# Convolution taps between score blocks, finished two tiles at a time, and the scores of both heads issued together

## The diff under test

1. `maxima` takes a list `between`: behind the maxima of each query block of pairs 0 to 2 now come 2, 2, 2 and 3 taps (`TAPS_S`). `TAPS` is set anew. Of the 124 taps of a layer, 54 stood in the list `TAPS`, 24 in `TAPS_TAIL` and 46 in the last stretch; now 68 stand in `TAPS`, 27 between the score blocks, 24 in `TAPS_TAIL` and 5 in the last stretch.
2. Taps are taken from two tiles at a time (0 and 1, then 2 and 3) where before they went round all open ones. The last tap of each tile signals by itself, and the column sums of tiles 0 and 1 wait for those two alone.
3. Both heads' scores of a query block are issued one right behind the other, ahead of an even step of the product; before, one was issued ahead of each step. Where there is an output step, it stands ahead of the odd step.

```diff
--- before.py
+++ after.py
@@ -115,7 +115,7 @@
            pt_ps=2 * QB * CT, pt_ready=2 * QB * CT, o_ps=CT, o_free=CT,
            ss_ps=CT, nms_ready=CT, exps_ready=CT, rdens_ready=CT, pts_ps=CT, pts_ready=2 * CT, os_ps=CT, os_ready=CT,
            ost_ps=CT, o_done=2 * CT, hist=16, hist_zero=1,
-           conv_done=1, c_sum=1, c_mean=1, c_cent=CT, c_sq=CT, c_var=1, c_sd=1, c_norm=CT, cz=CT, z_sq=CT, z_var=1, z_sd=1,
+           conv_done=CT, c_sum=1, c_mean=1, c_cent=CT, c_sq=CT, c_var=1, c_sd=1, c_norm=CT, cz=CT, z_sq=CT, z_var=1, z_sd=1,
            p_sq=1, p_var=1, p_sd=1, t_sq=1, t_var=1, t_sd=1, m_f=2 * CT, m_hi=2 * CT, m_lo=2 * CT,
            gm_act=4 * KT, ln_sum=4, ln_mean=4, ln_cent=8, ln_acc=2, sq_half=1, ln_sq=8, ln_var=2, ln_rest=2, ln_sd=2,
            sub_pool=2 * (KT - KS), a_hi=FT, a_lo=FT, vec_used=1)
@@ -865,7 +865,10 @@
                     ins = nc.vector.tensor_scalar(yp, up, tap, vec[:, V_CB + c:V_CB + c + 1], ALU.mult, ALU.add)
                 else:
                     ins = nc.vector.scalar_tensor_tensor(out=yp, in0=up, scalar=tap, in1=yp, op0=ALU.mult, op1=ALU.add)
-                tap_step[c] = st.of(ins)
+                if w < CW - 1:
+                    tap_step[c] = st.of(ins)
+                else:
+                    ins.then_inc(s["conv_done"], 1)
 
             def conv_taps(n, tiles):
 
@@ -873,7 +876,7 @@
                     open_ = [c for c in range(tiles) if tap_at[c] < CW]
                     if not open_:
                         return
-                    conv_tap(min(open_, key=lambda c: tap_step[c]))
+                    conv_tap(min((c for c in open_ if c // 2 == open_[0] // 2), key=lambda c: tap_step[c]))
 
             def conv_sample(l, c):
 
@@ -966,7 +969,7 @@
                 st.link(nc.vector.tensor_tensor(zswap[:], zswap[:], rope[:, 1, :], ALU.mult))
                 nc.vector.tensor_tensor(qk[:, j * CT + p, :], zcos[:], zswap[:], ALU.add).then_inc(s["rope_done"], 1)
 
-            def maxima(l, p):
+            def maxima(l, p, between=(0, 0, 0, 0)):
 
                 for q in range(QB):
                     w = (q + 1) * P
@@ -980,6 +983,7 @@
                     two = slice(2 * q, 2 * q + 2)
                     dve.wait_ge(s["s_free"], nth(l, "s_free", p * 2 * QB + 2 * q + 1))
                     nc.vector.tensor_scalar(nm8[p % 2][:, two], mx8[p % 2][:, two], -SCALE, None, ALU.mult).then_inc(s["nm_ready"], 1)
+                    conv_taps(between[q], CT)
 
             def denominators(l, p):
 
@@ -1051,7 +1055,7 @@
                     p, j = divmod(w - QKV0 - 3, 3)
                     if p >= 0:
                         if j == 0:
-                            maxima(l, p)
+                            maxima(l, p, TAPS_S)
                         elif j == 1:
                             denominators(l, p)
                         else:
@@ -1077,8 +1081,6 @@
                 sample_denominators(l, 2)
                 sample_maxima(l, 3)
                 conv_taps(CT * CW, CT)
-                st.wait(st.n)
-                dve.sem_inc(s["conv_done"], 1)
                 sample_denominators(l, 3)
                 dve.wait_ge(s["c_mean"], l + 1)
                 for c in range(CT):
@@ -1434,8 +1436,10 @@
                     if p < 0:
                         return
                     if j == 0:
-                        score_piece(l, p, k)
-                        if p and k % 2:
+                        if k % 2 == 0:
+                            score_piece(l, p, k)
+                            score_piece(l, p, k + 1)
+                        elif p:
                             output_step(l, p - 1, k // 2)
                     elif j == 1:
                         if k in (1, 2):
@@ -1492,8 +1496,10 @@
                 ins.then_inc(s["p_var"], 1)
                 pe.wait_ge(s["pt_ready"], nth(l, "pt_ready", 2 * QB * CT - 1))
                 pe.wait_ge(s["o_free"], nth(l, "o_free", CT - 1))
-                pe.wait_ge(s["conv_done"], l + 1)
-                column_sums(y, CONV_STAT, range(CT)).then_inc(s["c_sum"], 1)
+                for c in (0, 2):
+                    pe.wait_ge(s["conv_done"], nth(l, "conv_done", c + 1))
+                    ins = column_sums(y, CONV_STAT, range(c, c + 2), c == 0, c == 2)
+                ins.then_inc(s["c_sum"], 1)
                 sample_outputs(l, 2)
                 sample_back(l, 2)
                 pe.wait_ge(s["c_mean"], l + 1)
@@ -1582,7 +1588,8 @@
                 norm_last(l, 1, (0,), (3,))
 
 
-TAPS = [0, 0, 0, 5, 6, 5, 6, 5, 4, 4, 3, 0, 3, 2, 0, 3, 3, 0, 3, 2]
+TAPS = [0, 0, 0, 5, 5, 5, 5, 5, 3, 2, 0, 0, 5, 7, 0, 5, 9, 0, 5, 7]
+TAPS_S = [2, 2, 2, 3]
 TAPS_TAIL = [8, 8, 8]
```

## What the kernel has to compute

```python
def _mixer(h, pos, w_in, conv_w, conv_b, ...):
    z = h @ w_in
    q, k, v, g = jnp.split(z, [D_ATTN, 2 * D_ATTN, 3 * D_ATTN], axis=-1)
    q = _rope(...) * (HEAD_DIM ** -0.5)
    k = _rope(...)
    o = _dilated_attention_prompt(q, k, v)      # or with the caches, for the samples
    ga, gb = jnp.split(g, 2, axis=-1)
    u = ga * jax.nn.sigmoid(gb)
    u_hist = jnp.pad(u, ((0, 0), (CONV_HIST, 0), (0, 0)))
    cz = jax.nn.silu(_layernorm(_dwconv_causal(u_hist, conv_w, conv_b), conv_ln_g, conv_ln_b))
    merged = jnp.concatenate([_rmsnorm(o, beta_attn), _rmsnorm(cz, beta_conv)], axis=-1) @ w_out
    return merged, k, v, u_hist[:, -CONV_HIST:]
```

## Baseline

| what | value |
|---|---|
| median time | 1753.76 us |
| profiled execution | time 1753.72 us, span 1751.8 us |
| PE (TensorE matmul) | 1555.4 us busy, 89% of the span |
| DVE (VectorE) | 808.9 us busy, 46% |
| ACT (ScalarE) | 576.9 us busy, 33% |
| convolution taps, L867 | 240 instructions, 163.0 us busy, 743 ns each |
| score matmuls, L1297 | 128 records, 56.4 us busy, 564 ns each |
| chain that ended last, by engine | PE 81%, DVE 12%, ACT 4% |
| mean granted TensorE clock | 0.929 of full speed |

### Profiler output for the unedited kernel

One profiled execution on the slowest core, in us unless ns is written; L12 is line 12 of the kernel. 1 busy time (PEld: TensorE's weight loads), 2 busy tenths in 40 slices (PEclk: granted clock), 3 DMA queues, 4 the chain that ended last, 5 costly groups with the idle time before them and its releaser, 6 DMA issues.

```text
span 1751.8 us, 26106 instructions
## 1 busy us (share of the span) xinstructions
PE 1555.4 (89%) x11288; PEld 1391.6 (79%) x11288; DVE 808.9 (46%) x1145; ACT 576.9 (33%) x930; POOL 150.7 (9%) x130
## 2 busy tenths in 40 slices
PE   6999983696999999999969899836969999999995
PEld 3877761495999999989959876614959999999994
DVE  2874468537222222222267944685473333332225
ACT  3224461424332222222235244614353322222223
POOL 2000000024000000001131000000240000000112
PEclk8987996898999999999989979967989999999997
DMA  9573251052344444443213532420302222222321
GB/s 373 186 142 118 85 204 74 25 187 85 118 160 149 151 145 154 144 163 99 80 50 120 75 107 85 192 85 1 127 25 85 85 85 85 85 82 79 88 67 54
DMA packets 59521, 197.13 MB, mean 113 GB/s; under 512 B 22544, under 2 KB 22928, under 8 KB 48400
## 3 DMA queue, kind: packets, MB, share of 16 engines
q1 hardware_dynamic: 59408, 195.48, 33.7%
HBM read 187.27 MB, written 8.18 MB: 112 GB/s over the span
## 4 chain that ended last, share of the span: by engine, by line
PE 81%; DVE 12%; ACT 4%; issue 2%; DMA 1%; POOL 1%; SPq 0%; ACTq 0%; DVEq 0%; POOLq 0%
PE ps L1191 63%; DVE sb_y L867 5%; PE ps L1211 4%; PE ps L1297 3%; PE ps L1260 3%; PE ps L1220 2%; PE ps L1271 1%; PE ps L1318 1%; DVE sb_x L934 1%; ACT sb_E L586 1%; DMA sb_big<-w_ada 1%; DVE sb_rstd L939 1%; PE ps L1514 1%; PE ps L1370 1%; PE ps L1329 1%
## 5 line engine op out<-in xcount | busy, mean ns | idle before, releaser
L1191 PE MATMUL ps<-sb_h,sb_w_hi 128*128 128x288 f32 x4224 | 777.8, 300 | 0.0
L1191 PEld LDWEIGHTS ps<-sb_h,sb_w_hi 128*128 128x128 f32 x4224 | 631.6, 190 | 57.6 <-issue 56.7
L1191 PE MATMUL ps<-sb_h,sb_w_lo 128*128 128x288 f32 x2112 | 454.5, 296 | 0.0
L829 DVE TENSOR_TENSOR sb_w_lo<-sb_w_raw,sb_w_hi 128x1024 fp32r<-128x1024 f32 x192 | 239.6, 1249 | 380.2 <-ACT sb_w_hi L512 380.0
L1191 PEld LDWEIGHTS ps<-sb_h,sb_w_lo 128*128 128x128 f32 x2112 | 342.8, 190 | 0.0
L512 ACT ACTIVATE sb_w_hi<-sb_w_raw 128x1024 fp32r<-128x1024 f32 x192 | 201.7, 1052 | 188.4 <-PE ps L1191 171.8
L867 DVE SCALAR_TENSOR_TENSOR sb_y<-sb_uP,sb_vec,sb_y 128x512 f32<-128x512 f32 x240 | 163.0, 743 | 0.5
L1191 PE MATMUL ps<-sb_a_hi,sb_w_hi 128*128 128x288 f32 x704 | 151.5, 296 | 0.0
L1191 PE MATMUL ps<-sb_a_lo,sb_w_hi 128*128 128x288 f32 x704 | 150.2, 294 | 0.0
L1191 PE MATMUL ps<-sb_a_hi,sb_w_lo 128*128 128x288 f32 x704 | 150.0, 294 | 0.0
L1211 PE MATMUL ps<-sb_h,sb_w_hi 128*128 128x288 f32 x384 | 81.2, 333 | 65.2 <-DVE sb_h L852 50.4
(11 more groups left out here) (186 smaller groups left out, 1383.4 us busy)
## 6 DMA issues: line engine op xcount, KB each, us to landing
sb_w_raw<-w_mix SPq DMA_DIRECT2D x144, 512.0 KB, 3.5
sb_ring<-w_ada SPq DMA_DIRECT2D x40, 1024.0 KB, 5.9
sb_w_raw<-w_dn SPq DMA_DIRECT2D x32, 512.0 KB, 3.5
sb_ring<-vc_d SPq DMA_DIRECT2D x12, 1024.0 KB, 6.8
sb_big<-w_ada SPq DMA_DIRECT2D x8, 1024.0 KB, 12.5
sb_ring<-kc_d SPq DMA_DIRECT2D x8, 1024.0 KB, 7.9
sb_w_raw<-w_dn SPq DMA_DIRECT2D x16, 384.0 KB, 3.1
sb_cache_a<-kc_d SPq DMA_DIRECT2D x4, 1024.0 KB, 7.9
```

Of the source, the lines that this page charges most:

```text
L829: nc.vector.tensor_tensor(w_lo[:, g % NW, :], w_raw[:, g % NR, :], w_hi[:, g % NW, :].bitcast(F32), ALU.subtract)\
L1191: ins = nc.tensor.matmul(z[:, i], a[:, g % NW, w], b[:, k0 + k, i * H:(i + 1) * H], start=first and k == 0 and t == 0, stop=last and k == ...
```

## A guess before measuring

VectorE was taken to bound the layer's end, TensorE the stretch between score units. Wait 51 + column sums 4 + paired scores 17 - fuller VectorE 6 = 66 us, so 1687.5 us; range 1672 to 1704 us.

## On the chip

Run time went down by 5.5%.

The kernel with the change takes 1655.13 us (median of 4 runs, 1654.15 to 1657.87) where the kernel before took 1752.96 us in the same comparison: 97.8 us less, a ratio of 0.9445 with a 95% interval of 0.9429 to 0.9462. The profiled execution took 1657.87 us, its span is 1655.9 us, 95.9 us under the span before.

A forecast was written before the change was run, and what follows sets the result against it.

The forecast's parts named there:

- 51 us for the wait: End of each layer: TensorE's whole 25.6 us wait ahead of the column sums counted as removed, 2 x 25.6 us.
- 4 us for column sums: Column sums behind the wait: 16 matmuls took 6.07 us; about 2 us less per layer estimated.
- Five taps at the end: Layer end: five remaining taps take 3.3 us, ending near 275 us, ahead of TensorE's arrival at about 277 us.
- The step that failed: Score passes: pairing the scores gives about 17 us over six passes, one of them at half clock.
- its net number: Tap moves: 41 taps move forward, 27 between score blocks, the rest net into the units around them.
- Pairs in the later passes: Score passes: paired scores take 0.47 us, saving 0.35 of 0.82 us; same share gives 2.5 us of 5.9 us.
- The charge for a fuller VectorE: Score passes: 16 to 17 more taps, 11 us, fill VectorE to about 33 of some 36 us; 6 us charged.

The follow-up runs named there:

- the taps alone: Kernel after with scores put back to one ahead of each product step; tap places, lists and finish in twos kept: 1684.93 us against 1753.3 us, ratio 0.9608.

## Review

### Why the prediction was right in direction and too small in size

Below, a score pass is the stretch from the first score of one head pair to the first score of the next; each layer has three with product matmuls between the scores. The early taps are those behind the units 3 to 10 of the input projection.

**The main cause, foreseen.** The kernel is faster mainly because TensorE no longer waits 25.6 us in each layer for the last convolution taps. Moving the taps out of that end, with the early taps and the scores left as they were, took the kernel from 1752.8 to 1698.3 us, 54.5 us of the 97.8. The prediction had 51 us for the wait and 4 us for column sums that no longer start behind an idle stretch; the traces show 2 x 25.6 us and 2 x 2.2 us (6.07 to 3.88 us for 16 matmuls). Five taps at the end did finish ahead of TensorE, as reckoned from 0.66 us a tap.

**The step that failed: the two first score passes.** The prediction took the gain there from the score matmuls alone, about 2.5 us in a pass and some 4.7 us in one at half clock, and took only one of the two as slow. The rows show both at a mean granted clock of 0.69, and the products between the scores slowed as well: six product matmuls took 1.74 us there and 0.99 us in later passes. What had to be priced was the whole pass, at either clock. It went from 43.6 to 31.9 us in layer 0 and from 43.7 to 31.9 us in layer 1, 23.5 us where about 7 us had been counted, 16 us of the missing 32.

**Two things shorten the time at half clock or avoid it, and the change has both.** First, the heads' scores sharing the array: with pairs alone the kernel took 1715.0 us, 38.3 less, and both first passes took 31.5 to 31.9 us with the taps unchanged. With a small full-height matmul between the two heads of each pair it took 1746.4 us, about 9 us of it the small matmuls' own time, and in the profiled execution both passes were back at 44.1 to 44.2 us and 0.69. Second, a shorter idle time ahead of layer 1's first scores. In the kernel before VectorE was busy for 9.93 to 10.00 us of each 10 us in the units ahead of it, so its rotation of q and k came late and TensorE stood idle for 4.5 us. Moving 8 early taps to later units, and nothing else, brought that to about 1.2 us and the kernel to 1739.1 us, 13.7 less; the clock then stayed at 2.4 GHz through the pass (33.2 us). The prediction counted these 8 taps only within its net number and gave their removal no worth. In the full change the idle time shrank by 2.9 us, and layer 1's first pass began at full clock as it does with the taps alone; there the shorter idle time would have done without the pairs. So the two causes mostly overlap in layer 1: the taps alone saved 68.4 us and the pairs alone 38.3 us, 8.9 us more in sum than the change. In layer 0 the pairs made the difference: in the trace with the taps alone its first pass still took 43.7 us.

The Trainium skill, TensorE: Matmul & The Clock Gate, section "What's actually happening", says that the default state of the clock is throttled and that activity releases it. The traces agree in part: the clock does come back in every such pass, but in the first pass of the kernel before TensorE was busy for all 43.58 us and the granted clock was at half for 27.3 us of it; the measurement decides.

**Pairs in the later passes: mis-sized.** The prediction took its price from four records at the end of the attention, 0.47 us for two scores, and scaled it to 43% saved. Inside the passes the second head is nearly free: 0.42 us for a pair against 0.41 us for one score of the same size, and 3.2 to 3.3 us saved per pass where 2.5 us had been counted. The Trainium skill, same page, Part 3 on packing small matmuls, has a packed group last about as long as one of its matmuls; the 0.42 us agree. With the small matmul between them the two scores took 0.41 and 0.42 us one behind the other, so it is the sharing and not the order that pays.

**The charge for a fuller VectorE: too large.** The prediction took off 6 us for rotations, low parts and maxima that come late, and for that put VectorE at about 33 of 36 us in a pass. Its own terms give less: 17.9 us in a pass before and 11 us of added taps are 29 us, and 29.6 us of 35 were measured in pass 1 of layer 0. (The sum of 66 us taken from 1753.8 us gives 1687.8 us, not 1687.5 us; that changes nothing.) TensorE's idle time in that pass went from 2.1 to 1.8 us: the added taps landed in VectorE's idle time. What the trace shows of the charge is small: 0.4 us of waits for the maxima of the last pairs, which the kernel before does not have, and an estimated 2.4 us in layer 1's first pass. There TensorE stood idle for 2.1 us where it did for 1.3 us with pairs alone, and the 3.4 us at half clock behind it cost 1.6 us (six product matmuls took 1.31 for 0.80 us, 32 matmuls behind them 3.15 for 2.08 us). VectorE was busy for 7.6 of the 8.5 us ahead of that idle time; whether it came late or TensorE came early, no run separates.

**Still open.** Why the time at half clock differs between executions of the same kernel isn't settled: 1730.7 against 1740.8 us with 8 early taps moved, 1744.5 against 1753.8 us with a small matmul between the heads, and 1744.3 against 1751.5 to 1755.6 us in the kernel before, each time with the higher mean clock in the shorter one. Finishing the taps two tiles at a time was not run by itself; nothing in the traces puts a price on it (8 taps in a row take 5.29 us in both kernels).

### What to carry to other kernels

Read the granted clock of every stretch around a change, not of the span: a stretch at half clock is priced as a whole, and what lifts it can be worth several times the instructions that are touched (here 11.7 us in a pass where the scores themselves promised 2.5 to 4.7 us). Issue matmuls over the two halves of the rows as neighbours with nothing of full height between them. When deferred work piles up ahead of a wait, move it to where the engine idles while the bottleneck engine is busy, and then look at which fully busy stretch it can be taken out of as well.

### What the runs showed of the hardware

- TensorE at 100% busy stayed at half clock for 27.3 us in a pass that alternated one 64-row score with six full-height product matmuls; with the scores of both heads side by side it was back at full clock after 6.8 us in layer 0, behind the same idle time of 3.2 us. One traced pass with single scores behind 3.2 us of idle time was back after 3.4 us, so the long stretch is common here and not certain.
- An idle time of 4.5 to 4.8 us ahead of such a pass was followed by half clock in every trace, for 27.3 us with single or parted scores and for 3.4 us with pairs; after 1.2 to 1.6 us the clock stayed at 2.4 GHz through the pass with single scores (33.2 to 33.3 us). Inside a pass, 3.4 us at half clock followed an idle time of 2.1 us.
- One matmul of 16 columns between two scores over different halves of the rows undid their overlap completely (0.42 us for the pair became 0.41 + 0.32 + 0.42 us).
